# Decay rows of a gated DeltaNet: from transposes on TensorE to broadcast loads from DRAM

## What was changed

The cumulated log decays are also computed transposed, once, by two matmuls ahead of the main stage, and written to a DRAM scratch (`decay_d`). At the start of each iteration two DMAs read the eight rows of the iteration and broadcast them to all 128 partitions of `IT`. The transposes at slots 22 and 28 are gone. VectorE subtracts in place, in `IT`, behind the second convolution, with one slot between heads. ScalarE takes the exponentials of heads 0 and 1 behind the copy of the third job (slot 48) and those of heads 2 and 3 behind the tap copies of the third convolution (slot 53). The SiLU of the first convolution stands directly before that of the second, at slot 42. What is computed stays the same.

```diff
--- before.py
+++ after.py
@@ -89,7 +89,7 @@
 
 MOD_BANK = (0, 3, 3, 0)
 
-AT_LAST, AT_GB, AT_SSQ, AT_GV, AT_KK, AT_LOW = 2, (22, 28), 46, 52, (56, 59), 62
+AT_LAST, AT_SSQ, AT_GV, AT_KK, AT_LOW = 2, 46, 52, (56, 59), 62
 AT_TOK, AT_BLOCKS, AT_MOD0, AT_INVERSE, AT_FQ = 67, 67, 70, 75, 82
 AT_W, AT_D = (86, 91), (88, 93)
 AT_Y, AT_Z, AT_X, AT_O = (95, 102), (96, 103), (98, 105), (99, 106)
@@ -260,6 +260,7 @@
         macc = sb("macc", [P, 2, NC])
         stage = sb("stage", [P, MT, NC])
         beta_T = sb("beta_T", [P, MT, P], at=top[0] - 4 * MT * NC)
+        decay_T = sb("decay_T", [P, MT, P], at=top[0] - 4 * MT * NC + 4 * MT * P)
         SC = sb("SC", [P, KPC, 3 * P], at=at0)
         BI = sb("BI", [P, KPC, 3 * P], at=at0 + 4 * KPC * 3 * P)
         PT = sb("PT", [P, KPC, 3 * P], at=at0 + 8 * KPC * 3 * P)
@@ -297,6 +298,7 @@
         low_d = nc.dram_tensor("low_d", (KPC * QH, NBK, BK, BK), F32)
         inverse_d = nc.dram_tensor("inverse_d", (KPC * QH, NBK, BK, BK), F32)
         beta_d = nc.dram_tensor("beta_d", (MT, VH, P), F32)
+        decay_d = nc.dram_tensor("decay_d", (MT, VH, P), F32)
 
         acc = [ctx.enter_context(nc.psum_tensor(f"acc{p}", [P, MT, NC], F32)) for p in range(2)]
         bank = [ctx.enter_context(nc.psum_tensor(f"bank{p}", [P, NC], F32)) for p in range(4)]
@@ -311,11 +313,12 @@
         acc_free = [signal(f"acc_free{p}") for p in range(2)]
         own = {n: ctx.enter_context(nc.semaphore(f"{n}_order")) for n in ("act", "dve", "pool")}
         met = {n: signal(f"{n}_met") for n in ("pe", "act", "dve", "pool")}
-        c_in, x_in, p_in, g_in, ws_in, ln_in, stored, slots_granted, beta_out, beta_in = (
+        c_in, x_in, p_in, g_in, ws_in, ln_in, stored, slots_granted, beta_out, beta_in, decay_out = (
             signal(n) for n in ("c_in", "x_in", "p_in", "g_in", "ws_in", "ln_in", "stored", "slots_granted",
-                                "beta_out", "beta_in"))
+                                "beta_out", "beta_in", "decay_out"))
         low_out, inv_in = (signal(n, 16 * NBK) for n in ("low_out", "inv_in"))
         low_in, inv_out = (signal(n, 16) for n in ("low_in", "inv_out"))
+        decay_in = signal("decay_in", 16 * MT)
 
 
         N = {}
@@ -329,7 +332,7 @@
                 macc_ready=MODS, mcol_done=MODS, mod_made=MODS,
                 turned=3, cur_made=1, tap_made=3, conv_made=3, silu_made=3, sq_made=1, ssq_done=1, rn_made=1, qk_made=1,
                 tok_done=2, k_tok_in=1, v_tok_in=1,
-                gb_done=4, d_made=4, decay_made=4, kk_done=4, low_made=4, it_masked=4, tt_zero=1, yn_zero=1,
+                d_made=4, decay_made=4, kk_done=4, low_made=4, it_masked=4, tt_zero=1, yn_zero=1,
                 inv_made=1, t_turned=2 * len(LEVELS), w_done=4 * len(LEVELS), w_made=4 * len(LEVELS),
                 d_done=4 * len(LEVELS), tt_made=4 * len(LEVELS), vb_made=4,
                 y_done=4 * MT, yn_made=4 * MT, z_done=4 * MT, r_made=4 * MT, x_done=4 * MT, vn_made=4 * MT,
@@ -607,7 +610,10 @@
             decay_sums = bank[1][:, 0:MT * VH].rearrange("p (m h) -> p m h", m=MT)
             activate(heads[:, 0, :, :], decay_sums, ACT.Copy)
             activate(heads[:, 1, :, :], decay_sums, ACT.Exp)
+            activate(decay_T[0:VH, :, :], bank[1][0:VH, 2 * P:4 * P].rearrange("p (m c) -> p m c", m=MT), ACT.Copy)
             activate(flat(fcum), bank[3][:, 0:MT * FH], ACT.Copy, "sums_in", 1)
+            o.after()
+            act.dma_start(decay_d[:, :, :].rearrange("m h c -> h m c"), decay_T[0:VH, :, :]).then_inc(decay_out.sem, 16)
             act.wait_ge(N["decay_left"].sem, 1)
             activate(heads[:, 4, :, :], heads[:, 4, :, :], ACT.Exp, "heads_made", 1)
             act.wait_ge(beta_out.sem, 16)
@@ -617,6 +623,7 @@
                     src = src.rearrange("r b i c -> (r b) i c")
                     at = (h * MT + t) * 2 * NBK
                     act.dma_start(beta_b[at:at + 2 * NBK, :, :], src).then_inc(beta_in.sem, 16)
+            act.wait_ge(decay_out.sem, 16)
             o.end()
 
             for i in range(NCH):
@@ -652,6 +659,12 @@
                     wait("conv_made", k + 1)
                     activate(dst[:, :, :], dst[:, :, :], ACT.Silu, "silu_made", k + 1)
 
+                if i:
+                    act.wait_ge(N["yc_done"].sem, i)
+                for t in range(MT):
+                    src = decay_d[t, i * VPC:(i + 1) * VPC, :].rearrange("(h r) c -> h (r c)", r=2)
+                    act.dma_start(IT[:, :, 2 * t:2 * t + 2, :].rearrange("p h r c -> p h (r c)"),
+                                  src.partition_broadcast(P)).then_inc(decay_in.sem, 16)
                 if i:
                     to(1)
                     take_last(i - 1)
@@ -660,18 +673,13 @@
                 take_job(i, J_GQ, stage[:, :, :])
                 to(KT + 2)
                 tap_copies(0, QC)
-                for n in range(2):
-                    to(AT_GB[n] + 3)
-                    for h in (2 * n, 2 * n + 1):
-                        wait("d_made", h + 1)
-                        activate(IT[:, h, :, :], IT[:, h, :, :], ACT.Exp, "decay_made", h + 1)
-                silu(0, QC)
                 to(2 * KT)
                 wait("turned", 1)
                 take_job(i, J_GK, stage[:, :, :])
                 to(2 * KT + 2)
                 tap_copies(1, KC)
                 to(AT_SSQ - 4)
+                silu(0, QC)
                 silu(1, KC)
                 o.after()
                 for n in range(4):
@@ -689,8 +697,16 @@
                 to(3 * KT)
                 wait("turned", 2)
                 take_job(i, J_GV, stage[:, :, :])
+
+                def decays(n):
+                    for h in (2 * n, 2 * n + 1):
+                        wait("d_made", h + 1)
+                        activate(IT[:, h, :, :], IT[:, h, :, :], ACT.Exp, "decay_made", h + 1)
+
+                decays(0)
                 to(AT_GV + 1)
                 tap_copies(2, VC)
+                decays(1)
                 to(AT_LOW)
                 wait("low_made", KPC)
                 for b in range(NBK):
@@ -1140,16 +1156,15 @@
 
                 to(KT + 4)
                 convolve(0, 1)
-                for n in range(2):
-                    to(AT_GB[n] + 2)
-                    for h in (2 * n, 2 * n + 1):
-                        wait("gb_done", h + 1)
-                        for q in range(QH):
-                            t, r = divmod(q, 2)
-                            ts(IT[:, h, q, :], bank[(h + 2) % 4][:, q * P:(q + 1) * P], cur[:, 0, t, 2 * h + r:2 * h + r + 1],
-                               0.0, ALU.subtract, ALU.min, *(("d_made", h + 1) if q == QH - 1 else ()))
                 to(2 * KT + 4)
                 convolve(1, 1)
+                dve.wait_ge(decay_in.sem, decay_in.value(i, 16 * MT))
+                for h in range(KPC):
+                    next_slot()
+                    for q in range(QH):
+                        t, r = divmod(q, 2)
+                        ts(IT[:, h, q, :], IT[:, h, q, :], cur[:, 0, t, 2 * h + r:2 * h + r + 1],
+                           0.0, ALU.subtract, ALU.min, *(("d_made", h + 1) if q == QH - 1 else ()))
                 to(AT_GV)
                 wait("rn_made", 1)
                 for n in range(4):
@@ -1529,6 +1544,7 @@
             for m in range(MT):
                 mm(bank[1][:, m * VH:(m + 1) * VH], upper[:, :], sm2[:, m, VH:2 * VH])
                 mm(bank[1][:, (MT + m) * VH:(MT + m + 1) * VH], ones[:, :], sm2[:, m, VH:2 * VH])
+                mm(bank[1][0:VH, (2 + m) * P:(3 + m) * P], sm2[:, m, VH:2 * VH], upper[:, :])
             mm(bank[3][:, 0:FH], upper[:, :], sm2[:, 0, 2 * VH:NSM])
             mm(bank[3][:, FH:2 * FH], ones[:, :], sm2[:, 0, 2 * VH:NSM], True, False)
             mm(bank[3][:, FH:2 * FH], upper[:, :], sm2[:, 1, 2 * VH:NSM], False, True).then_inc(N["sums_done"].sem, 1)
@@ -1577,29 +1593,15 @@
                 if i:
                     pe.wait_ge(N["ya_made"].sem, i)
                 turn_stage(0, "turned", 1)
-                for n in range(2):
-                    to(AT_GB[n])
-                    if n == 0:
-                        wait("cur_made", 1)
-                        if i:
-                            pe.wait_ge(N["ch_made"].sem, i)
-                    else:
-                        wait("conv_made", 1)
-                    for h in (2 * n, 2 * n + 1):
-                        for q in range(QH):
-                            t, r = divmod(q, 2)
-                            g_col = cur[:, 0, t, 2 * h + r:2 * h + r + 1].broadcast_to([P, P])
-                            last = turn(bank[(h + 2) % 4][:, q * P:(q + 1) * P], g_col)
-                        last.then_inc(N["gb_done"].sem, 1)
                 to(2 * KT + 2)
                 wait_taken(i, J_GK)
-                wait("d_made", 2)
+                if i:
+                    pe.wait_ge(N["ch_made"].sem, i)
                 turn_stage(2, "turned", 2)
                 to(AT_SSQ)
 
                 wait("sq_made", 1)
```

(1 more changed line is left out.)

## The program it belongs to

```python
u = x * (1 + scale1) + shift1
(cb, cc, ch, gq, gk, gv, gz, gb, ga, fq, fk, fv, ff, ma, mb, mc) = jnp.split(u @ w_in[l], split_points, axis=-1)
...
# gated DeltaNet, chunked
qkv = jax.nn.silu(causal_depthwise_conv(jnp.concatenate([q, k, v], axis=-1), conv_w))
q, k = l2_normalize(q), l2_normalize(k)                 # per head of 128
g = -jnp.exp(a_log) * jax.nn.softplus(a_logit + dt_bias)
g = jnp.cumsum(chunks(g), axis=-1)
decay = jnp.exp(jnp.where(tril, g[..., :, None] - g[..., None, :], -jnp.inf))
lower = jnp.where(strict, jnp.einsum('bhncd,bhnsd->bhncs', k_beta, k) * decay, 0.0)
intra = jnp.where(tril, jnp.einsum('bhncd,bhnsd->bhncs', q, k) * decay, 0.0)
```

## The kernel as it stood

| | before |
|---|---|
| time, median of 3 (lowest to highest) | 2716.72 us (2715.53 to 2721.03) |
| profiled execution, its span | 2720.68 us, 2718.8 us |
| TensorE (PE) busy | 2529.9 us, 93% |
| VectorE (DVE) busy | 1764.2 us, 65% |
| ScalarE (ACT) busy | 1184.1 us, 44% |
| GpSimd (POOL) busy | 84.1 us, 3% |
| table loads of ScalarE | 30, 38.5 us |
| DMA traffic | 537.13 MB, mean 198 GB/s |

### One profiled run, no edit

How to read it: one execution, slowest core, us unless ns; L and a number is a source line. 1 busy time by engine, 2 the same in 40 slices (tenths; PEclk the granted TensorE clock), 3 DMA queues, 4 the chain that set the end, 5 groups by cost and what they waited for, 6 DMA issues and landing times. The chain is left out here.

```text
span 2718.8 us, 36030 instructions
## 1 busy us (share of the span) xinstructions
PE 2529.9 (93%) x12102; PEld 2114.3 (78%) x12102; DVE 1764.2 (65%) x2354; ACT 1184.1 (44%) x1456; POOL 84.1 (3%) x89
## 2 busy tenths in 40 slices
PE   2189999899999999999999999999999999999997
PEld 1177888788878888788788888887878888888885
DVE  6867877687767777687744555555675645546556
ACT  0045354543445353535444444444354354453443
POOL 0001010011001010101000000000000000000000
PEclk7579999999999999999999999999999999999998
DMA  8845667655765667566666666566645666666665
GB/s 277 292 156 172 192 200 234 201 178 170 241 209 176 191 219 233 181 185 189 213 203 190 196 191 195 186 190 226 195 134 185 194 191 188 194 186 193 191 186 179
DMA packets 296669, 537.13 MB, mean 198 GB/s; under 512 B 39056, under 2 KB 40528, under 8 KB 295248
## 3 DMA queue, kind: packets, MB, share of 16 engines
q1 hardware_dynamic: 270928, 523.83, 60.9%
q10 hardware_dynamic: 25600, 11.48, 1.5%
HBM read 532.06 MB, written 3.18 MB: 197 GB/s over the span
## 5 line engine op out<-in xcount | busy, mean ns | idle before, releaser
L946 DVE TENSOR_TENSOR w_lo<-raw,w_hi 128x1024 fp32r<-128x1024 f32 x803 | 986.1, 1228 | 770.7 <-ACT w_hi L528 724.8
L528 ACT ACTIVATE w_hi<-raw 128x1024 fp32r<-128x1024 f32 x803 | 846.8, 1059 | 1141.2 <-PE acc L1448 882.4
L1448 PE MATMUL acc<-w_hi,u_hi 128*128 128x512 f32 x2176 | 873.5, 401 | 12.3 <-DVE w_lo L946 11.4
L1448 PE MATMUL acc<-w_hi,u_lo 128*128 128x512 f32 x2176 | 853.8, 392 | 0.0
L1448 PE MATMUL acc<-w_lo,u_hi 128*128 128x512 f32 x2176 | 853.7, 392 | 0.0
L1448 PEld LDWEIGHTS acc<-w_hi,u_hi 128*128 128x128 f32 x2176 | 413.3, 190 | 105.6 <-DVE w_lo L946 23.8
L1448 PEld LDWEIGHTS acc<-w_hi,u_lo 128*128 128x128 f32 x2176 | 412.2, 189 | 88.7
L1448 PEld LDWEIGHTS acc<-w_lo,u_hi 128*128 128x128 f32 x2176 | 413.0, 190 | 81.5 <-issue 1.0
L1448 PE MATMUL acc<-w_hi,z_hi 128*128 128x512 f32 x1024 | 398.8, 389 | 0.0
L1448 PE MATMUL acc<-w_hi,z_lo 128*128 128x512 f32 x1024 | 398.4, 389 | 0.0
L1448 PE MATMUL acc<-w_lo,z_hi 128*128 128x512 f32 x1024 | 398.3, 389 | 0.0
(11 more groups left out here) (234 smaller groups left out, 1460.8 us busy)
## 6 DMA issues: line engine op xcount, KB each, us to landing
raw<-in_w_in SPq DMA_DIRECT2D x416, 512.0 KB, 4.2
raw<-in_w_ff SPq DMA_DIRECT2D x259, 512.0 KB, 4.2
raw<-in_w_ada SPq DMA_DIRECT2D x192, 512.0 KB, 4.5
raw<-in_w_branch_a SPq DMA_DIRECT2D x32, 512.0 KB, 4.7
raw<-in_w_branch_b SPq DMA_DIRECT2D x32, 512.0 KB, 4.7
raw<-in_w_branch_c SPq DMA_DIRECT2D x32, 512.0 KB, 4.7
raw<-in_w_o SPq DMA_DIRECT2D x32, 512.0 KB, 4.8
x_sb<-in_x ACTq DMA_DIRECT2D x1, 2048.0 KB, 9.1
```

The lines of the kernel that those rows point to most:

```text
L528: a.activation(w_hi[:, u % PARTS, :, :], raw[:, rl % RAWS, :, :], ACT.Copy).then_inc(hi_ready.sem, 1)
L946: v.tensor_tensor(w_lo[:, u % PARTS, :, :], raw[:, rl % RAWS, :, :], w_hi[:, u % PARTS, :, :], ALU.subtract).then_inc(lo_ready.sem, 1)
L1448: return t_.matmul(dst, lhsT, rhs, start=start, stop=stop)
```

## Timing with the edit

Faster: a run takes 1.0% less time than it did.

| | before | after |
|---|---|---|
| time, median (lowest to highest) | 2718.59 us (2715.53 to 2721.03), 4 runs | 2689.15 us (2687.23 to 2696.93), 4 runs |
| ratio to before, 95% interval | | 0.9898 (0.9875 to 0.9921) |
| profiled execution, its span | 2720.68 us, 2718.8 us | 2696.93 us, 2695.0 us |
| PE, VectorE, ScalarE busy | 2529.9, 1764.2, 1184.1 us | 2520.8, 1759.1, 1183.6 us |
| granted PE clock, mean | 0.962 | 0.965 |

The changed kernel is faster by 1.0%, 29 us. Its profiled execution was the slowest of its four, so the two traces differ by less, 23.8 us.

What follows compares the result with a forecast made beforehand. TensorE, busy 93% of the span, was taken to set the pace. Gains of 8 + 22 + 9 + 7 = 46 us, less 8 us given back, made about 38 us: 2679 us, range 2656 to 2704 us.

Steps and rivals of the forecast that it cites:

- The wait for the copy: TensorE's wait for ScalarE's late copy of the second job's accumulator, about 22 us over four iterations, was expected to go.
- The slow clock behind it: After that wait PE is granted 0.50, then 0.68 of its clock; this loss, about 9 us in four iterations, should go.
- Removing the 64 transposes: Dropping the 16 decay transposes of each iteration, 1.03 us for eight, was to save 8 us in all.
- The waits for `w_lo`: Some 7 of TensorE's 10.7 us of waits for w_lo, partly around the first group of exponentials, were expected to go.
- The give-back: Extra loads, lumped VectorE subtractions, SiLU before the norms and later exponentials were allowed 2 us per iteration, 8 us.
- The stop of 12 us per iteration: Opposite case: late norms and weight splits stop PE at norm sums or behind slot 48; 2724 us; slower-by-over-0.2% chance 0.05.

## Review

### Why the prediction was right, and where it was too high

The forecast was 2679 us, a gain of 38 us. Measured were 2689.15 us against 2718.59 us, a gain of 29 us, ratio 0.9898 (0.9875 to 0.9921): the right side, within the range of 2656 to 2704 us, 10 us above the forecast time.

Some words: ScalarE splits off the high part of the weights (`w_hi`), VectorE the low part (`w_lo`), and TensorE can't go on without both. A slot is one tile of the weights (128 rows by 512 columns) on TensorE, 16 of them are a job, and at a job's end ScalarE copies its accumulator for TensorE to transpose. There are four iterations.

**The main cause: two pairs of exponentials stood in ScalarE's order where VectorE was always late.** Before, ScalarE stood 5.3 to 8.0 us at the first exponential of each pair until VectorE had subtracted; ahead of the first pair VectorE still had a convolution, ahead of the second its own splits of weights, for one of which it had waited 1.64 us for ScalarE. In the third iteration:

```profile
794.34 0.63 ACT L522 ACTIVATE IT<-IT 128x512 f32<-128x512 f32 x1 [8.00 <-DVE IT L934]
```

Behind it in the same order were splits of the weights and the copy of the second job, so neither was made: VectorE in turn stood 4.01 us for `w_hi`, and TensorE 4.5 to 5.6 us per iteration for the copy. Moving only the exponentials in the kernel before took TensorE's waits for copies from 22.6 to 2.5 us and the time to 2696.07 us, ratio 0.9910 (0.9889 to 0.9930), nearly all of the change's gain. The other way round, the changed kernel with exponentials, subtractions and SiLU back at the old places, but the decay rows still from DRAM, took 2721.20 us, ratio 1.0002 (0.9984 to 1.0020). The Trainium skill, "PSUM — Partial Sum Buffer", section "Engine vs sequencer instructions", states that the queues of ScalarE and VectorE are strict FIFO. The trace agrees: with everything at the old places ScalarE stood 7.62 us at one exponential, and made no `w_hi` in that time. That it is the standing and not the exponentials' own 2.5 us per iteration is read from the trace; no run has the exponentials early without the wait. But work of much the same length there, the SiLU and its table load of 2.34 us put back early with the exponentials left late, kept the time at 2689.14 us.

**The wait for the copy, forecast to give 22 us: right.** At the second job's copy it fell from 21.4 us in the four iterations to 0.3 us.

**The slow clock behind it, forecast to give 9 us: right at its place, but part came back elsewhere.** Behind the four waits before (from, to; length, busy us of five engines, granted clock, DMA):

```profile
217.30:223.00 5.70, 5.64 (x19) 4.85 (x20) 4.17 (x5) 3.46 (x7) 0.00 (x0) 0.56 0.65 193
511.40:517.00 5.60, 5.58 (x20) 4.79 (x21) 4.07 (x5) 3.43 (x6) 0.00 (x0) 0.60 0.66 191
810.10:816.00 5.90, 5.88 (x25) 5.13 (x25) 4.26 (x5) 4.08 (x7) 0.00 (x0) 0.77 0.67 200
1104.40:1110.00 5.60, 5.56 (x18) 4.75 (x19) 4.07 (x5) 3.45 (x6) 0.00 (x0) 0.51 0.64 188
```

Length times the clock not granted adds up to 8.9 us. In the changed kernel the 20 us around the same copy were granted 1.00, 0.99, 1.00 and 1.00. But the stretches of slow clock behind other, shorter waits, worked out the same way, lost 8.5 us in the profiled execution before (three stretches between 619 and 1362 us) and 13.6 us in that of the changed kernel (five between 320 and 1338 us). That is one execution of each; the others have no trace.

**Removing the 64 transposes, forecast to give 8 us: this step failed for the most part.** They are 8 us of TensorE's work, but what it saves here it waits for `w_lo` a little later. With the 64 transposes issued again in the changed kernel, unused, the median was 2689.11 us (0.9909, 0.9876 to 0.9943), and TensorE's waits for `w_lo` fell from 11.7 to 6.7 us; in the kernels without transposes and with late exponentials they were 11.7 to 14.3 us. With the transposes gone and everything else at the old places the wait for `w_lo` rose from 10.7 to 16.5 us, and the interval of the time leaves room for 4 us of gain. How much of the 8 us is left is open: the kernel before with late exponentials, which has the transposes, lies 3 us above the whole change by the ratios, and it too waits 10.9 us for `w_lo`.

**The waits for `w_lo`, forecast to fall by 7 us: wrong.** They went from 10.7 to 11.7 us. The term was too large from the start: only 4.8 of the 10.7 us stood near the exponentials, 1.76 and 2.14 us of it in two long waits, and 2.1 us stood behind the four iterations, out of the change's reach. The two long ones did go, but new ones of 0.78, 1.77 and 1.13 us came near slot 44, behind the second convolution. These are the waits that go again when the transposes are put back, so this step and the one before are one: together they were forecast to give 15 us and gave about 7 us in the profiled executions.

**The give-back, allowed at 8 us: partly seen.** TensorE now waits 0.78 us in each iteration for the scaling by the norms, 3.1 us in all, because exponentials of heads 0 and 1 stand in front of two splits of weights; moved behind the tap copies that wait went, and the time was 2688.78 us. The broadcast loads, issued twice, gave 2692.74 us with no more waits for `w_lo`: by the trace they are a few us at most. VectorE's subtractions have no price that the runs resolve (2692.28 us with them early, and 2.6 us more of waits for `w_lo`). The stop of 12 us per iteration that would have made the kernel slower did not come: nothing stood at the norm sums.

**The SiLU** mattered only together with the exponentials: early alone 2689.14 us, ratio 0.9899; late with exponentials and subtractions early 2706.69 us, ratio 0.9945 (0.9928 to 0.9962). So the early exponentials, with the subtractions, cost about half of the gain without it, and the SiLU in front of the copy makes it the whole.

What stays open, beside the rest of the 8 us: what sets the pace of `w_lo` near slot 44. In the second iteration of the changed kernel VectorE is busy 27.25 of the 34 us up to 500 us, and ScalarE there waits for weights to land, up to 4.43 us, which are loaded only when VectorE frees a buffer. That loop is read from the trace and was not tested.

### What to carry to other kernels

On an engine that works in program order, look at what stands behind a wait, not at the wait: a piece that nobody needs for 25 slots should not be placed where its producer is just in time, if the feeding of the bottleneck engine queues behind it. Work taken off the busiest engine counts only where that engine is not being waited for or starved; ask of each stretch whether the saved time would be handed to the next wait. One move tried alone in the old kernel can show that most of a larger change, here the DRAM scratch and its broadcast loads, brings little: 0.9910 came from the move, 0.9898 from all of it.

### What had not been expected of the hardware

The same wait can cost very different amounts of clock. In the changed kernel PE stood 1.79 us for `W_a` in the first iteration, and in the kernel with the transposes back just as long in the second. The timeline row of PE, then the stretch around it (busy us, clock, DMA), first of the changed kernel:

```profile
320.71 2.99 PE L1463 MATMUL bank<-TT,W_a 128*128 128x64 f32 x16 [1.79 <-DVE W_a L953]
```

```profile
320.00:332.00 12.00, 11.29 (x44) 10.16 (x45) 8.83 (x23) 1.06 (x1) 0.00 (x0) 0.57 0.54 172
```

and of the one with the transposes back:

```profile
604.83 2.14 PE L1463 MATMUL bank<-TT,W_a 128*128 128x64 f32 x16 [1.79 <-DVE W_a L953]
```

```profile
604.00:616.00 12.00, 11.17 (x77) 10.20 (x78) 11.10 (x28) 3.02 (x6) 0.00 (x0) 1.00 0.62 200
```

The first was granted 0.57 of the clock over 12 us, much of it at the lower level of 1.2 GHz, which loses 12 x 0.43 = 5.2 us; the second lost nothing. Within the changed kernel, the 12 us from the wait of 1.77 us for `w_lo` (518 to 530 us) were granted 0.86, a loss of 1.7 us. Whether such differences make the 8 us by which the profiled execution of the changed kernel, 2696.93 us, lies above its median, or the spread of the runs of one kernel (2686.87 to 2698.98 us), is not shown: the other executions have no trace. The Trainium skill, "TensorE: Matmul & The Clock Gate", Part 1, says of the slow matmuls at a kernel's start that their number is "run-variable". The rows here are of two kernels and not of two runs of one, so no run shows that; they show that in the middle of a kernel a wait of the same length need not have the same price.
